# The RG-LRU's prompt convolution: from diagonal products on TensorE to four steps on VectorE

## What was changed

The diagonals, their products and ScalarE's move to `xc` go. VectorE makes `xc` itself: one `tensor_scalar` (first tap and bias) and three `scalar_tensor_tensor` (one tap each) over 1024 elements, and then the cast. Chunk j + 1 is convolved before the rest of chunk j.

```diff
# TensorE
                     for j in range(4):
                         cg = pr * 4 + j
-                        e.wait_ge(DVE.sem, DVE.at("dgr", q, cg))
-                        e.wait_ge(ACT.sem, ACT.at("x", q, pr, j, 1))
-                        for ti, (t0, n) in enumerate(TILES):
-                            b, s, v = acc.take(("xc", q, cg, ti), ACT, "xc", q, cg, ti)
-                            e.wait_ge(s, v)
-                            for tap in range(4):
-                                t = e.matmul(PS[:, b, :], dgr[:, tap, :], xrb[:, j, t0 + tap + 1:t0 + tap + 1 + n], start=tap == 0, stop=tap == 3)
-                            t.then_inc(PE.sem, PE.up("xc", q, cg, ti))
                         e.wait_ge(DVE.sem, DVE.at("xcb", q, cg))
# ScalarE
-                        for ti, (t0, n) in enumerate(TILES):
-                            e.wait_ge(PE.sem, PE.at("xc", q, cg, ti))
-                            e.activation(xc[:, t0:t0 + n], PS[:, acc.bank(("xc", q, cg, ti)), :], AF.Identity, bias=prm[:, P_CRB + cg:P_CRB + cg + 1]).then_inc(ACT.sem, ACT.up("xc", q, cg, ti))
# VectorE
                     if pr == 1:
-                        e.wait_ge(PE.sem, PE.at("xc", q, 3, 1))
+                        e.wait_ge(DVE.sem, DVE.n)
...
+                    def conv(j):
+                        cg = pr * 4 + j
+                        xc, xcb = RW[j % 2][0:2]
+                        e.wait_ge(ACT.sem, ACT.at("x", q, pr, j, 1))
+                        if cg > 1:
+                            e.wait_ge(DVE.sem, DVE.at("lru", q, cg - 2))
+                        e.tensor_scalar(xc[:, :], xrb[:, j, 1:1025], prm[:, P_CRW + cg:P_CRW + cg + 1], prm[:, P_CRB + cg:P_CRB + cg + 1], op0=ALU.mult, op1=ALU.add).then_inc(DVE.sem, DVE.up())
+                        for tap in range(1, 4):
+                            e.wait_ge(DVE.sem, DVE.n)
+                            e.scalar_tensor_tensor(xc[:, :], xrb[:, j, tap + 1:tap + 1025], prm[:, P_CRW + tap * 8 + cg:P_CRW + tap * 8 + cg + 1], xc[:, :], op0=ALU.mult, op1=ALU.add).then_inc(DVE.sem, DVE.up())
+                        e.wait_ge(DVE.sem, DVE.n)
+                        if cg > 1:
+                            e.wait_ge(PE.sem, PE.at("ri", q, cg - 2, 1, 1))
+                        e.tensor_copy(xcb[:, :], xc[:, :]).then_inc(DVE.sem, DVE.up("xcb", q, cg))
+                    conv(0)
                     for j in range(4):
                         cg = pr * 4 + j
                         xc, xcb, rr, ii, aa, mu, hh_ = RW[j % 2]
-                        if cg > 0:
-                            e.wait_ge(PE.sem, PE.at("xc", q, cg - 1, 1))
-                        for tap in range(4):
-                            t = e.tensor_scalar(dgr[:, tap, :], idf[:, :], prm[:, P_CRW + tap * 8 + cg:P_CRW + tap * 8 + cg + 1], None, op0=ALU.mult)
-                        t.then_inc(DVE.sem, DVE.up("dgr", q, cg))
-                        e.wait_ge(ACT.sem, ACT.at("xc", q, cg, 1))
-                        e.tensor_copy(xcb[:, :], xc[:, :]).then_inc(DVE.sem, DVE.up("xcb", q, cg))
+                        if j < 3:
+                            conv(j + 1)
                         e.wait_ge(ACT.sem, ACT.at("ri", q, cg, 1, 1))
                         e.tensor_tensor(ii[:, :], ii[:, :], xc[:, :], ALU.mult).then_inc(DVE.sem, DVE.up())
```

## The computation

```python
def causal_conv(x, buf, w, b):
    T = x.shape[1]
    xp = jnp.concatenate([buf.astype(x.dtype), x], axis=1)
    y = b.astype(x.dtype)
    for j in range(CONV_W):                     # CONV_W = 4
        y = y + w[j].astype(x.dtype) * xp[:, j:j + T]
    return y, xp[:, -(CONV_W - 1):]

def rglru(xc, h0, w_a, b_a, w_x, b_x, lam):     # 8 heads of 128 channels
    xf = xc.astype(jnp.float32)
    xh = xf.reshape(B, T, RNN_HEADS, RNN_HD)
    r = jax.nn.sigmoid(jnp.einsum('bthi,hij->bthj', xh, w_a) + b_a).reshape(B, T, D_RNN)
    i = jax.nn.sigmoid(jnp.einsum('bthi,hij->bthj', xh, w_x) + b_x).reshape(B, T, D_RNN)
    log_a = -LRU_C * r * jax.nn.softplus(-lam)
    a = jnp.exp(log_a)
    u = jnp.sqrt(-jnp.expm1(2.0 * log_a)) * (i * xf)
    # h = a_t * h + u_t, token by token
...
    y_rnn = rmsnorm(hs * jax.nn.gelu(gr), w['g_rnn_out'])
```

## Where the time went without the edit

| of the profiled execution | |
|---|---|
| its own time | 3459.91 us |
| span of the slowest core (of the eight: 3445.3 to 3458.4) | 3458.4 us |
| PE busy | 2410.1 us (70%) |
| DVE busy | 1026.5 us (30%) |
| ACT busy | 762.0 us (22%) |
| PE, the diagonal products (L694), x128 | 54.7 us busy, 182.7 us idle before them |
| window 740 to 960 us (q = 0): PE, DVE, ACT busy | 89.3, 57.8, 99.4 us of 220 |
| window 1600 to 1835 us (q = 1): PE, DVE, ACT busy | 94.5, 75.8, 86.3 us of 235 |

### Profiler output for the unedited kernel

How to read it: one execution, slowest core, us unless ns; L and a number is a source line. 1 busy time by engine, 2 the same in 40 slices (tenths; PEclk the granted TensorE clock), 3 DMA queues, 4 the chain that set the end, 5 groups by cost and what they waited for, 6 DMA issues and landing times.

```text
span 3458.4 us, 36753 instructions; the slowest of 8 cores (3445.3 to 3458.4 us)
## 1 busy us (share of the span) xinstructions
PE 2410.1 (70%) x13558; PEld 1351.4 (39%) x13558; DVE 1026.5 (30%) x2052; ACT 762.0 (22%) x1241; POOL 164.6 (5%) x293
## 2 busy tenths in 40 slices
PE   2267265855249448363723699877999999999995
PEld 0122132322024123121302366543666666666663
DVE  0056622122250320323133175321322222222235
ACT  1022221224521433324241031111320010110211
POOL 0024100000000000000000000000000000000000
PEclk8555577966559669576856799988999999999997
DMA  9936412200132103011117854798434444444443
GB/s 155 154 93 212 163 45 48 49 1 7 35 105 52 22 1 74 0 37 24 25 24 195 160 85 82 141 162 150 77 62 75 76 77 78 75 74 74 74 74 99
DMA packets 79116, 277.91 MB, mean 80 GB/s; under 512 B 12972, under 2 KB 54700, under 8 KB 56320
## 3 DMA queue, kind: packets, MB, share of 16 engines
q0 software_dynamic: 32528, 198.81, 33.3%
q1 hardware_dynamic: 46416, 76.76, 7.2%
HBM read 443.26 MB, written 31.10 MB: 137 GB/s over the span
## 4 chain that ended last, share of the span: by engine, by line
PE 61%; DVE 14%; DMA 11%; ACT 7%; issue 6%; DVEq 1%; ACTq 0%; POOL 0%; SPq 0%; POOLq 0%
PE ps L921 13%; PE ps L935 13%; PE ps L580 5%; PE ps L683 5%; PE ps L755 3%; PE ps L907 3%; PE ps L774 3%; PE ps L589 3%; DMA ws<-w_in 3%; PE ps L694 2%; DVE Ct L1405 1%; DMA Ct<-s_C 1%; DMA ws<-w_mv 1%; DMA hs<-cv 1%; DVE hh L1603 1%
## 5 line engine op out<-in xcount | busy, mean ns | idle before, releaser
L921 PE MATMUL ps<-hq,hs 128*128 128x347 bf16 (+1 forms) x3072 | 456.7, 312 | 3.9 <-DVE tmp L1802 3.9
L935 PE MATMUL ps<-hG,hs 128*128 128x347 bf16 (+1 forms) x3072 | 453.8, 311 | 0.0
L921 PEld LDWEIGHTS ps<-hq,hs 128*128 128x128 bf16 x3072 | 301.4, 98 | 158.9 <-issue 4.5
L935 PEld LDWEIGHTS ps<-hG,hs 128*128 128x128 bf16 x3072 | 300.4, 98 | 152.7
L1252 ACT ACTIVATE hG<-tmp 128x347 bf16<-128x347 f32 (+1 forms) x192 | 94.5, 493 | 698.2 <-DVE tmp L1802 698.2
L1802 DVE SCALAR_TENSOR_TENSOR tmp<-ps,nsum 128x347 f32<-128x347 f32 (+1 forms) x192 | 99.6, 519 | 347.1 <-PE ps L921 346.6
L683 PE MATMUL ps<-xn,ws 128*128 128x512 bf16 x768 | 178.2, 397 | 11.1 <-ACT gel L1114 9.2
L694 PE MATMUL ps<-xrb,dgr 128*128 128x512 bf16 x128 | 54.7, 604 | 182.7 <-DVE dgr L1593 182.7
L580 PE MATMUL ps<-ws,xn 128*128 128x512 bf16 x768 | 173.9, 391 | 1.5 <-DVE C L1545 1.5
L1808 DVE TENSOR_TENSOR X<-X,ps 128x347 f32<-128x347 f32 x144 | 74.4, 516 | 264.9 <-PE ps L935 264.9
L774 PE MATMUL ps<-hq,hs 128*128 128x347 bf16 (+1 forms) x768 | 118.2, 317 | 12.8 <-DMA hs<-w_cq 8.1
(11 more groups left out here) (385 smaller groups left out, 2742.9 us busy)
## 6 DMA issues: line engine op xcount, KB each, us to landing
ws<-w_in POOLq DMA_DIRECT2D x26, 2048.0 KB, 15.3
hs<-w_up POOLq DMA_DIRECT2D x32, 1024.0 KB, 9.2
hs<-w_down POOLq DMA_DIRECT2D x32, 1024.0 KB, 9.1
Ct<-s_C SPq DMA_DIRECT2D x16, 1024.0 KB, 6.0
o_sC<-Ct SPq DMA_DIRECT2D x16, 1024.0 KB, 5.3
hs<-ck POOLq DMA_DIRECT2D x16, 1024.0 KB, 9.8
hs<-cv POOLq DMA_DIRECT2D x16, 1024.0 KB, 19.7
X<-xT SPq DMA_DIRECT2D x4, 2080.0 KB, 24.1
```

Source lines behind the costliest of these rows:

```text
L921: t = e.matmul(PS[:, b, 0:n], slot[:, c, j * 128:(j + 1) * 128], hq[:, c, t0:t0 + n], start=c == 0, stop=c == 15)
L935: t = e.matmul(PS[:, b, 0:n], slot[:, c, j * 128:(j + 1) * 128], hG[:, c, t0:t0 + n], start=c == 0, stop=c == 15)
```

## Expected

No engine but the RG-LRU chain of waits was taken as the bound. Groups of 67.5 instead of 105 us and 52 instead of 85, two in each pass, save 141 us: 3320 us, range 3293 to 3348.

## Timing with the edit

The kernel now needs 3.6% less time.

The kernel after the change takes 3341.38 us in the median of 4 runs (3325.24 to 3653.37), beside 3460.03 us (3458.58 to 3464.38) for the kernel before on the same chip. The ratio is 0.964 with an interval of 0.9593 to 0.9686: faster by 3.6%. In some executions one half of the chip shows a lower granted clock and takes longer (here the run of 3653.37 us, with 0.72 on cores 4 to 7): the ratios of this document leave these out, the medians do not. The other runs are 3349.65, 3333.11 and 3325.24 us, with 3333.11 in their middle. The profiled execution is the one of 3349.65 us.

The account below looks back on a forecast made before the run.

Parts of the forecast that it names:

- the mechanism: RG-LRU stage: the next chunk, cast before the current one is finished, runs gate products and ScalarE work beside VectorE's scan and output.
- its larger effect: RG-LRU chunks: casting the chunk ahead early gains more than taking out diagonals, products and move; no separate size given.
- The sum: RG-LRU groups of four: 37.5 us saved in the second pass, 33 in the first, two groups each, 141 us.
- A convolution with its cast: VectorE, per chunk: convolution steps at 1.25 us each, with the cast 5.7 us.
- a step with it: Second pass, the two middle chunks of a group: 5.7 + 1.3 + 8.76 = 15.8 us, filled by VectorE.
- a first chunk: Second pass, first chunk of a group: 5.7 + 11.07 + 8.76 = 25.5 us.
- The price of one tap: One VectorE convolution step: between a 1024-element tensor-tensor operation, 1.21 us, and four 256-element ones of 0.51; taken as 1.25.
- the upper bound: One VectorE convolution step: at most four times the 0.51 us of a 256-element operation.
- The way to a slower kernel: RG-LRU: steps of 2.06 us or more, nothing overlapped, sixteen chunks about 2.6 us longer, 3502 us; slower by over 0.2%: chance 0.02.
- The stages behind move up whole: Stages after the RG-LRU scan: they wait for its end and should move up whole; no separate size given.

Follow-up runs that it names:

- run 5: Not a run's number: in "the best run 5 us", the changed kernel's best run, 3325.24 us, lies 5 us above the forecast 3320 us.

## Looking back

### Why the prediction was right

The forecast was 3320 us (3293 to 3348), faster. The direction, the mechanism and the range held: the median of 3341.38 us is 21 us above the forecast, the best run 5 us.

**The main cause is that consecutive chunks overlap, not that VectorE convolves.** The kernel goes over its tokens in two passes, and in each takes the 1024 channels in two groups of four chunks of 128. Before, a chunk of the second pass was a serial chain of 26.26 us: diagonals to cast 6.43, gate products and ScalarE 11.07, scan and output 8.76. With the convolution one chunk ahead a step is 16 us and the four groups of chunks take 235 us instead of 370. With the same VectorE convolution put at the start of its own chunk, a chunk takes 25.70 us and the kernel is no faster at all (ratio 1.0003, interval 0.9969 to 1.0037). With the products kept on TensorE but the chunks run ahead all the same, the ratio is 0.9574 (0.9552 to 0.9596), beside 0.964 (0.9593 to 0.9686) for the change. TensorE's clock is not the cause: in the second group of the second pass the granted clock is 0.54 before and 0.51 after.

**Where the 135 us come from.** The prediction held that the change gains less by taking out diagonals, products and move than by its larger effect, the cast ahead, which lets gates and ScalarE run beside VectorE. The experiments part the gain in three. With VectorE convolving at the start of each chunk the four groups shorten by 4 us, which the time does not show. With the convolution a chunk ahead but the cast still at the start of its own chunk they shorten by 65 us (ratio of the time 0.9843, 0.9799 to 0.9886): another 61 us, the convolution hidden in VectorE's waiting. With the cast ahead too they shorten by 135: another 70 us, the 11 us of gates and ScalarE hidden behind scan and output. So the cast ahead is the larger part, as forecast, but the middle one, which the prediction did not name by itself, is nearly as large.

**The sum.** It forecast 33 us a group in the first pass and 37.5 in the second, 141 together. Measured: 31.8, 32.2, 34.5 and 36.3, 134.8 together. With 134.8 the prediction's own sum, 3460.86 - 134.8, gives 3326 us, beside 3325.24 us in the best run. The missing 6 us lie in the group's own terms. A convolution with its cast was put at 5.7 us and measured 1685.85 - 1680.01 = 5.84 us; a step with it, put at 15.8, took 15.9 to 16.3 us, of which VectorE is busy 14.56: it also pauses between dependent operations, in places 0.17 to 0.53 us; a first chunk, put at 25.5, took 26.3 us. The first group of the second pass had also been cheaper before than four times 26.26 us: 102.4 us from its first diagonals to the end of its last sum, since its first eight products took 1.91 us at a granted clock of 1.00, where later ones took 3.59 us at 0.50, and its second eight 3.19 us.

The price of one tap was bounded between 1.21 and 2.06 us and taken as 1.25; the trace has 1.28 us:

```profile
L1586 DVE SCALAR_TENSOR_TENSOR xc<-xrb,prm,xc 128x1024 f32<-128x1024 bf16 x12 | 15.4, 1284 | 1.3
...
L1601 DVE TENSOR_TENSOR mu<-mu,ii 128x1024 f32<-128x1024 f32 x4 | 4.9, 1224 | 5.3 <-ACT mu L1124 4.5 <-DVE ii L1598 0.9
```

So a tap over 1024 elements is a tensor-tensor operation plus 60 ns; scaling a 256-element row by four, the upper bound, counted its fixed part four times (514 ns for 256 elements and 1284 for 1024 give a fixed part of about a quarter of a microsecond, an estimate that takes the two rows for the same kind of operation). The Trainium skill, page "VectorE: DVE Perf Modes", section "The TRN2 errata — SBUF-src ops pay a fixed extra latency per instruction", gives (N + 151) / 0.96 ns for an fp32 tensor-tensor add, thus, as an estimate, 1224 ns for 1024 elements. The second row above, a multiplication, agrees with its 1224 ns.

**The way to a slower kernel** asked for taps of 2.06 us or more and no overlap. Neither came.

**The stages behind move up whole.** They did: on core 0, whose span fell from 3446.0 to 3314.0 us, the 132 us saved are nearly those of the groups. Behind the last scan the memory stage shows nearly the same waits, 24.94 us for weights before and 24.33 after. In the profiled execution the slowest cores lost more elsewhere: cores 4 and 5 took 264 and 266 us, instead of 236 and 237, from the first start of the matmul at L580 to the first of the input products, in code that the change does not touch; the granted clock in the window 470 to 760 us is 0.71 and 0.70 on them, 0.81 before. What held the run of 3333.11 us back is not shown.

### What to carry to other kernels

When no engine is full and the chain passes through all of them in turn, ask first whether the next tile can start while this one finishes, and try that with the work left where it is; moving work between engines is a second question, priced by the engine that becomes the busiest. Then find the instruction that releases the other engines (here a cast of 0.69 us): issuing it one tile earlier was worth 70 us, beside 61 for hiding the whole convolution before it. And price a step of the new pipeline by the fullest engine's operations and the pauses between them: 14.6 us of operations in a step of 16 with the convolution on VectorE, 10.7 in one of 11.6 with the products left on TensorE.

### What the hardware showed that was not expected

In the second pass the convolution was cheaper on the engine that it had been taken from. In a kernel that keeps the diagonal products on TensorE and runs the chunks ahead, the two groups of that pass take 62.5 and 60.1 us, with the change 70.3 and 68.6. VectorE and ScalarE are evenly loaded in the last group; with the convolution on VectorE, VectorE alone is near its limit. In the first pass, where VectorE has no output to write, it is the other way round, by little: 44.4 and 54.2 us with the products ahead, 43.2 and 53.1 with the change. There ScalarE, which also moves the products' sum to `xc`, is the fuller engine (43.6 of 54.2 us in the second group, VectorE 25.7), and VectorE waits 4.76 us for it in every chunk. In the time of the whole kernel the two are barely told apart: 0.9574 and 0.964, each beside its own runs of the kernel before, have intervals that touch. The last group in the changed kernel and in the one with the products ahead (us, busy time and count of each engine, granted clock, DMA share, GB/s):

```profile
1653.70:1722.30 68.60, 8.69 (x16) 1.67 (x16) 58.39 (x53) 38.50 (x40) 0.37 (x1) 0.51 0.15 31
```

```profile
1618.00:1678.10 60.10, 18.29 (x48) 4.96 (x48) 43.06 (x53) 43.82 (x49) 0.41 (x1) 0.62 0.19 35
```

The third to fifth busy times are VectorE's, ScalarE's and GpSimd's: 58.39 us of 68.60 on VectorE with the change, 43.06 and 43.82 us of 60.10 on VectorE and ScalarE with the products ahead. TensorE's granted clock is 0.51 in the first, close to the lower of its two levels (1.2 of 2.4 GHz), and 0.62 in the second: there two chunks' products follow 2.1 us behind the input products, and the sixteen take 3.85 us at a granted clock of 1.00; the third chunk's eight take 2.75 us at 0.68 and the last one's 3.57 us at 0.50.
